# Moving fetched expert rows between the stages of the second span's mixing: fewer in the scan, more in the convolution and the output projection

## What was changed

Three entries of the table that says how many rows each stage of span 1 takes are different: 40 for 68 in the scan, 32 for 20 in the convolution, 24 for 14 in the output projection. The sum over the table falls from 204 to 198. The rows outside the table are 42 in the choice of experts and the rest of the 256 in the first segment of the dense experts: 10 before, 16 now. No operation is added or taken away; rows change place.

```diff
-ROWS = {"norm": 6, "lora": 4, "turn": 4, "low": 8, "head": 28, "conv": 20, "scan": 68,
-        "gate": 4, "w_out": 14, "norm2": 8, "side": 40}
+ROWS = {"norm": 6, "lora": 4, "turn": 4, "low": 8, "head": 28, "conv": 32, "scan": 40,
+        "gate": 4, "w_out": 24, "norm2": 8, "side": 40}
```

## What the kernel has to compute

```python
h = rms_norm(x, norm_mix)
proj = h @ w_in                       # 2048 x 6144: r, k, v | B, C, xc
...                                   # token shift, low-rank decay, gates
y = rwkv7_scan(r, decay, k, v, kk, a) # chunks of 64 frames, state carried on
y_conv = b_gate * causal_depthwise_conv(c_gate * xc, conv_w)
x = x + concat(y_rwkv * g, y_conv) @ w_out
h2 = rms_norm(x, norm_ffn)
# PEER: per token 8 heads x top 16 of 16384 experts
u = jnp.take(u_tab, it, axis=0)                       # rows of 2048
act = jax.nn.gelu(jnp.einsum('pd,pkd->pk', xt, u)) * gt
vv = jnp.take(v_tab, it, axis=0)
out = jnp.einsum('pk,pkd->pd', act, vv)
```

## Baseline

| | |
|---|---|
| time, median of 3 | 3846.07 us (3841.76 to 3855.5) |
| the profiled execution, its time and span | 3849.52 us, 3847.7 us |
| TensorE matmul busy | 3469.6 us, 90% |
| VectorE busy | 2644.8 us, 69% |
| ScalarE, GpSimd busy | 838.4 us and 842.1 us, 22% each |
| DMA | 279 GB/s mean |
| chain that ended last | PE 58%, DVE 23%, DMA 12%, issue 5%, ACT 2% |

### Its profile

How to read it: one execution, slowest core, us unless ns; L and a number is a source line. 1 busy time by engine, 2 the same in 40 slices (tenths; PEclk the granted TensorE clock), 3 DMA queues, 4 the chain that set the end, 5 groups by cost and what they waited for, 6 DMA issues and landing times.

```text
span 3847.7 us, 52712 instructions
## 1 busy us (share of the span) xinstructions
PE 3469.6 (90%) x22838; PEld 2940.3 (76%) x22838; DVE 2644.8 (69%) x3298; ACT 838.4 (22%) x1004; POOL 842.1 (22%) x516
## 2 busy tenths in 40 slices
PE   8999998993899976798997889999999999999898
PEld 6889977882788865546886778777778877887787
DVE  3874643799687379945998766666676666776645
ACT  2542223001121001101002422112222221212233
POOL 0000000223311023321221023333343333333300
PEclk9999999996999988899999999999999999999999
DMA  3432234788678777886887488889998988999854
GB/s 126 148 137 80 91 121 185 286 338 311 260 293 296 278 283 281 296 360 257 312 323 299 175 305 351 353 349 363 366 365 334 344 351 349 371 360 354 321 192 175
DMA packets 177255, 1071.69 MB, mean 279 GB/s; under 512 B 16256, under 2 KB 49152, under 8 KB 49408
## 3 DMA queue, kind: packets, MB, share of 16 engines
q0 software_dynamic: 73728, 536.90, 36.2%
q1 hardware_dynamic: 100992, 514.64, 35.8%
q10 hardware_dynamic: 2304, 16.78, 1.1%
HBM read 1047.29 MB, written 20.97 MB: 278 GB/s over the span
## 4 chain that ended last, share of the span: by engine, by line
PE 58%; DVE 23%; DMA 12%; issue 5%; ACT 2%; POOL 0%; DVEq 0%; SPq 0%; POOLq 0%; ACTq 0%
PE bank L882 22%; PE bank L638 12%; DVE gath L1264 7%; DMA gath<-in_peer_v,pick_i 5%; PE bank L660 4%; DMA ring<-in_peer_v 3%; DVE acc L1270 2%; PE bank L634 2%; PE bank L832 2%; PE bank L908 2%; PE bank L910 2%; PE bank L909 2%; PE bank L635 2%; PE bank L636 2%; DMA gath<-in_peer_u,pick_i 1%
## 5 line engine op out<-in xcount | busy, mean ns | idle before, releaser
L638 PE MATMUL bank<-hT,ring 128*128 128x256 f32 (+1 forms) x3680 | 810.9, 380 | 17.6 <-DVE hT L1359 16.2
L638 PEld LDWEIGHTS bank<-hT,ring 128*128 128x128 f32 x3680 | 695.1, 190 | 122.6 <-DVE hT L1359 16.9
L1770 POOL DMA_INDIRECT gath<-in_peer_v,pick_i x256 | 504.5, 1971 | 1056.9 <-DVE acc L1270 1006.0
L1770 POOL DMA_INDIRECT gath<-in_peer_u,pick_i x256 | 337.4, 1318 | 1727.3 <-DVE dots L1264 982.1
L1270 DVE SCALAR_TENSOR_TENSOR acc<-gath,gates,acc 128x2048 f32<-128x2048 f32 x256 | 601.3, 2349 | 86.1 <-DMA gath<-in_peer_v,pick_i 78.3
L882 PE MATMUL bank<-hT,ring 128*128 128x256 f32 x2656 | 598.5, 387 | 43.7 <-DVE S L1725 43.7
L1264 DVE CUSTOM_DVE_ANT_0 gath<-gath,h 128x2048 f32<-128x2048 f32 x256 | 582.8, 2290 | 56.5 <-DMA gath<-in_peer_u,pick_i 50.6
L882 PEld LDWEIGHTS bank<-hT,ring 128*128 128x128 f32 x2656 | 513.0, 194 | 123.4 <-DVE S L1725 47.1
L908 PE MATMUL bank<-S_r,yT_r 128*128 128x512 f32 x1024 | 404.2, 395 | 19.8 <-issue 8.4
L910 PE MATMUL bank<-S_r 128*128 128x512 f32 x1024 | 400.2, 391 | 0.0
L882 PE MATMUL bank<-hT,h 128*128 128x256 f32 x1440 | 328.6, 389 | 38.0 <-DVE S L1725 38.0
(11 more groups left out here) (278 smaller groups left out, 4517.0 us busy)
## 6 DMA issues: line engine op xcount, KB each, us to landing
ring<-in_w_in SPq DMA_DIRECT2D x96, 1024.0 KB, 4.8
ring<-in_peer_uT SPq DMA_DIRECT2D x83, 1024.0 KB, 9.5
ring<-in_peer_v SPq DMA_DIRECT2D x77, 1024.0 KB, 7.8
ring<-in_wq SPq DMA_DIRECT2D x64, 1024.0 KB, 6.3
h<-in_peer_v SPq DMA_DIRECT2D x51, 1024.0 KB, 7.8
h<-in_peer_uT SPq DMA_DIRECT2D x45, 1024.0 KB, 11.4
ring<-in_w_out SPq DMA_DIRECT2D x32, 1024.0 KB, 5.0
gate_scr<-yT ACTq DMA_DIRECT2D x16, 1024.0 KB, 3.9
```

What stands on the lines that cost most here:

```text
L638: mm = pe.matmul(banks[i % 4][:, 0:n], ring[:, slot, k * P:(k + 1) * P], rhs(k), start=(k == 0), stop=(k == KT - 1))
L1770: pool.indirect_dma_start(gath[:, slot, :], None, A[("peer_u", "peer_v")[table]], bass.IndirectOffsetOnAxis(ap=pick_i[:, b, k:k + 1], axis ...
```

## On the chip

The edit saved 0.73% of the run time.

The changed kernel takes 3820.59 us (3810.56 to 3823.11, 5 runs) against 3846.11 us for the kernel before: a ratio of 0.9927, 95% interval 0.9909 to 0.9944. It is 25.5 us faster; the prediction was 3825 us, 21 us faster. The spans of the two profiled executions are 3847.7 and 3819.5 us, 28.2 us apart. The part ahead of the convolution's projection, where all kernels of this document have the same instructions, ended between 1208.4 and 1216.3 us in the eight traces, so a difference of a few us in one stretch of one trace is not sure by itself.

The account below looks back on a forecast made before the run. The prediction took VectorE to bound span 1's scan and TensorE the convolution. Its terms, -57 + 3 + 15 + 18 = -21 us, gave 3825 us, with a range of 3806 to 3847.

Parts of the forecast that it names:

- The scan was to give back 57 of the 64 us: Span 1's scan, bound by VectorE: removing 28 rows of 2.29 us takes out 64 us of VectorE time, credited as 57.
- the one about dependencies between the engines: Scan: about 187 us of VectorE beside 185 us of TensorE work lets dependencies show, so 57 us is credited, not 64.
- The convolution was to cost 3 us: Convolution: 12 added rows, 27 us, fit VectorE's 93 us of slack; transfers rise to about 360 GB/s, late weights cost 3.
- The output projection was to cost 15 us: Output projection: ten added rows, waiting for gathers, use up 34 us of slack and put about 15 us onto the path.
- a pace of 4.97 us a row: Output projection: rows wait for their gathers and come every 4.97 us; ten more at that pace end at 1757.4.
- The first segment of the experts was to cost 18 us: First expert segment: six added rows cost 14 us at bare VectorE speed, 22 at the observed 3.7 us pace; 18 taken.
- the four terms: Scan -57, convolution +3, output projection +15, first expert segment +18: in sum -21 us.

## Review

### Why the prediction was right

The main cause of the gain is that VectorE bounded span 1's scan and that each row in it took VectorE 2.29 us in program order. With 28 rows fewer VectorE was busy 60 us less in the scan, and the stretch of convolution, scan and gating went from 433.3 to 385.4 us, 47.9 us shorter. With the 28 rows left in place and only their dot products cut to 64 of 2048 columns, every gather still running, it was 36.7 us shorter: three quarters of it comes back through VectorE's time alone. Of the other 11 us, 3 are time that VectorE still spent on the short rows and 8 are more idle time: it waited 22.0 us for gathers there, 8.1 in the kernel before and 1.7 with the change.

Point by point:

- **The scan was to give back 57 of the 64 us that its 28 rows take of VectorE.** Right in its mechanism, 9 us too large: it gave 47.9. The step taken too lightly is the one about dependencies between the engines. VectorE lost 60 us of work and its idle time in the scan grew by 12 (17.3 to 29.3 us). The return is not a fixed price per row: with 6, 10 and 12 rows moved alone the stretch got 17.5, 18.1 and 23.3 us shorter, 58.9 in all, and moved together 47.9. Of the 28 rows, the last six gave 5.6 us together, the 22 before them 42.3. Six moved alone gave 2.9 us each, more than the 2.29 us that VectorE spends on one: there VectorE was busy 13.2 us less and idle 4.3 us less (17.3 to 13.0), beside TensorE busy 8.8 us less at a clock of 0.83 for 0.81. Why it waited less, and how much of that is one execution differing from another, no run settles.
- **The convolution was to cost 3 us, for weights that come late.** It cost nothing. It took up 12 rows, VectorE's busy time there grew by 25 us, transfers rose from 280 to 353 GB/s, and TensorE's matmuls filled 153.43 us as before. With those 12 rows alone moved the kernel took 3823.91 us, ratio 0.9945: this one move has most of the gain.
- **The output projection was to cost 15 us.** The mechanism, that the ten rows use up VectorE's 34 us of slack and put the rest on the path, is what the trace shows: the next norm operation starts right behind the last row, and the chain passes through gathers where it passed through a weight transfer and TensorE. The size was wrong: 5.3 us, and 5.8 with the ten rows moved alone. The term rested on a pace of 4.97 us a row that was read while the residual, the gain and the weights were all being loaded; the ten later rows came at 3.9 us each, 38.9 us for 49.7. That fits the transfers: rows 4.97 us apart stood beside 422 GB/s in all, the ten later ones beside 421, but there only weights ran beside the gathers, one 1.05 MB tile per 6.9 us of matmuls, 152 GB/s, which leaves 269 GB/s for gathers, 3.9 us for one. This is an estimate worked out from the traces and was not tried by itself. The Trainium skill ("DMA: Bandwidth & Descriptors", "Issuing engines are not separate DMA queues") says that transfers started by different engines end up on the same 16 DMA engines and interleave. The trace agrees: with gathers and weight loads started by different engines, the DMA share over the whole stretch was 0.99 at 407 GB/s.
- **The first segment of the experts was to cost 18 us.** Right: 17.4 us, and 18.9 with the six rows moved alone, 2.9 to 3.2 us a row. TensorE waits there for one-hot operands that VectorE makes only after the rows, so every row delays it; its idle time in the segment grew from 14.4 to 29.6 us. With six rows moved there from the scan and nothing else, the kernel was no faster at all (ratio 1.0012, 1.0002 to 1.0022). With the change made without this part, 46 rows left in the scan, it took 3808.49 us, ratio 0.9904 (0.9887 to 0.992), against the change's 0.9927 (0.9909 to 0.9944).

So the four terms were forecast as -57, +3, +15 and +18, and came as -47.9, 0, +5.3 and +17.4. The forecast total of 3825 us against 3820.59 owes its closeness in part to luck: a gain that was 9 us too large and costs that were 13 us too large nearly cancel. The stretches outside the four terms moved by -0.8, +2.2 and -4.4 us; these are not explained, and the first lies ahead of the first instruction that the change moves.

### What to carry to other kernels

Work that fills an in-order engine's stream is priced by the stage it stands in: free where another engine bounds (12 rows for nothing beside full TensorE), somewhere about its own time where that engine bounds (here 0.9 to 2.9 us for an operation of 2.29, less as more of it leaves), and at the pace of its transfers where it must wait for them (here 3.9 to 5.0 us a row, of which the slack paid the first 34 us). Price each destination by what stands right behind the moved work; a destination whose next instruction feeds a waiting TensorE, as the first expert segment here, can cost as much as the crowded stage did. When a pace is extrapolated past the end of the observed stretch, check which other transfers were running while it was read.

### What the runs showed of the hardware beyond that

The core sustained 407 GB/s over the 104 us of the output projection, with gathers and weight loads together at a DMA share of 0.99. The Trainium skill ("DMA: Bandwidth & Descriptors", "Where 436 GB/s comes from") puts the ceiling of the port side at 435 GB/s, and the limit of HBM at about 358 GB/s a core, a stack's 716 GB/s over two cores. This run stayed below the first; with one core at work, its reads from HBM went above the second.

Taking VectorE's work out of the scan also took 18 us off TensorE's busy time for the same 3938 matmuls (192.98 to 174.82 us), as the granted clock rose from 0.81 to 0.89; busy time times clock is 156 us in both. And with hardly any VectorE time for rows left in it, all 68 cut to 64 of 2048 columns, the stretch of convolution, scan and gating was only 1.4 us shorter than with 40 full rows in the scan (384.0 and 385.4 us): the scan moved 357 GB/s at a DMA share of 0.90.
